# An encoder layer with product-key experts: the sums of gathered rows written as two operations over 512 columns instead of one over 1024

**Profiler page.** One profiled execution on the slowest core, in us unless ns is written; L12 is line 12 of the kernel. 1 busy time (PEld: TensorE's weight loads), 2 busy tenths in 40 slices (PEclk: granted clock), 3 DMA queues, 4 the chain that ended last, 5 costly groups with the idle time before them and its releaser, 6 DMA issues.

```text
span 3114.0 us, 43218 instructions
## 1 busy us (share of the span) xinstructions
PE 2873.2 (92%) x15980; PEld 2606.0 (84%) x15980; DVE 2169.2 (70%) x3699; ACT 1241.2 (40%) x2295; POOL 1313.9 (42%) x1038
## 2 busy tenths in 40 slices
PE   3996899999999999798989989889989999999997
PEld 3785687889999999798988889888888888788776
DVE  6456545887678787486867776555666888888887
ACT  3333553233367767243443434334432223323322
POOL 0002100000000000466866766665667888888882
PEclk9998899999999999898999989899989999999999
DMA  6420123225556565487878887777789999999996
GB/s 255 165 96 2 67 102 105 67 87 176 180 188 208 199 202 195 159 273 254 303 238 272 274 269 246 258 253 242 257 270 344 359 343 345 351 359 344 349 356 241
DMA packets 326206, 720.29 MB, mean 231 GB/s; under 512 B 41920, under 2 KB 157760, under 8 KB 324288
## 3 DMA queue, kind: packets, MB, share of 16 engines
q1 hardware_dynamic: 235968, 450.12, 41.5%
q0 software_dynamic: 90112, 268.76, 25.5%
HBM read 604.45 MB, written 114.29 MB: 231 GB/s over the span
## 4 chain that ended last, share of the span: by engine, by line
PE 56%; POOL 15%; issue 8%; DVE 3%; ACT 1%; DMA 1%; DVEq 0%; SPq 0%; ACTq 0%; POOLq 0%
PE mix L1353 46%; POOL picked_act L1779 8%; POOL rows L1786 7%; PE mix L111 5%; PE sps_all L1821 2%; PE sps_all L1839 1%; PE mix L1839 1%; ACT onehot L1552 1%; PE sps_all L1438 1%; DVE lo L101 1%; DMA rows<-in_v,eidx 0%; DVE onehot L1631 0%; DVE ys L1690 0%; DMA wq_raw<-in_w_q 0%; ACT hi L96 0%
## 5 line engine op out<-in xcount | busy, mean ns | idle before, releaser
L1779 POOL DMA_INDIRECT picked_act<-act_early,aidx x384 | 455.6, 1186 | 988.6 <-DMA act_early<-gelu 871.8
L1353 PE MATMUL mix<-a_hi,hi 128*128 128x320 f32 (+1 forms) x3072 | 836.8, 325 | 38.5 <-issue 35.6
L1353 PE MATMUL mix<-a_hi,lo 128*128 128x320 f32 (+1 forms) x3072 | 834.6, 325 | 39.7 <-issue 39.1
L1353 PE MATMUL mix<-a_lo,hi 128*128 128x320 f32 (+1 forms) x3072 | 835.0, 325 | 36.6 <-issue 35.9
L101 DVE TENSOR_TENSOR lo<-raw,hi 128x1024 fp32r<-128x1024 f32 x384 | 469.7, 1223 | 525.6 <-ACT hi L96 447.6
L1786 POOL DMA_INDIRECT rows<-in_v,eidx x512 | 649.2, 1268 | 386.0 <-DVE ys L1690 215.6
L1690 DVE SCALAR_TENSOR_TENSOR ys<-rows,coef,ys 128x1024 f32<-128x1024 f32 x504 | 630.2, 1282 | 69.7 <-DMA rows<-in_v,eidx 53.3
L1353 PEld LDWEIGHTS mix<-a_lo,hi 128*128 128x128 f32 x3072 | 553.1, 194 | 51.8 <-issue 51.6
L1353 PEld LDWEIGHTS mix<-a_hi,lo 128*128 128x128 f32 x3072 | 553.6, 194 | 49.0 <-issue 48.7
L1353 PEld LDWEIGHTS mix<-a_hi,hi 128*128 128x128 f32 x3072 | 552.7, 194 | 46.2 <-issue 42.3
L96 ACT ACTIVATE hi<-raw 128x1024 fp32r<-128x1024 f32 x384 | 404.7, 1054 | 398.0 <-PE mix L1839 335.0
(11 more groups left out here) (266 smaller groups left out, 3932.5 us busy)
## 6 DMA issues: line engine op xcount, KB each, us to landing
raw<-in_u SPq DMA_DIRECT2D x256, 512.0 KB
raw<-in_v SPq DMA_DIRECT2D x128, 512.0 KB
act_late<-gelu SPq DMA_DIRECT2D x128, 320.0 KB
act_in<-act_late SPq DMA_DIRECT2D x128, 256.0 KB
act_early<-gelu SPq DMA_DIRECT2D x128, 192.0 KB
gate_d<-free_lo SPq DMA_DIRECT2D x19, 1024.0 KB
gt<-gate_d SPq DMA_DIRECT2D x64, 256.0 KB
free_lo<-gate_d SPq DMA_DIRECT2D x64, 256.0 KB
```

Of the source, the lines that this page charges most:

```text
L1353: done = pe.matmul(dst, w, a[:, k, cols], start=first, stop=last)
L1779: pool.indirect_dma_start(out=g.picked_act[:, e:e + 1], out_offset=None, in_=act_tables[e // (EARLY * CHOSEN)], in_offset=bass.IndirectOff ...
```

**Old kernel.**

| what | value |
|---|---|
| median time | 3125.69 us |
| the profiled execution: its own time | 3115.85 us |
| its span | 3114.0 us |
| TensorE matmuls busy | 2873.2 us (92%) |
| VectorE busy | 2169.2 us (70%), 3699 instructions |
| GpSimd busy | 1313.9 us (42%), 1038 instructions |
| ScalarE busy | 1241.2 us (40%) |
| row sums, VectorE (L1690) | 504 of 1282 ns, 630.2 us |
| lo parts, VectorE (L101) | 384 of 1223 ns, 469.7 us |
| row gathers, GpSimd (L1786) | 512 of 1268 ns, 649.2 us |
| activation picks, GpSimd (L1779) | 512, 633.5 us |
| the chain that ended last | TensorE 56% of the span, GpSimd 15%, gaps without a wait ("issue") 8%, VectorE 3% |

**Computes.**

```python
s = einsum('thpd,hpnd->thpn', q, sub_keys)             # 8 heads, 2 x 128 sub-keys
... # top 16 of the 16 x 16 candidates of each head -> experts (T, 128), gates (T, 128)
def block(xb, eb, gb):
    a = gelu(einsum('td,ted->te', xb, u_tab[eb]))
    coeff = gb * a
    return einsum('te,ted->td', coeff, v_tab[eb])      # 128 rows of 1024 per token
x = x + gate2 * rmsnorm(y, g_post_ffn)
```

**Modification.** The multiply (first two rows of a token tile) and the multiply-add (the others) are each issued twice, over columns 0 to 511 and 512 to 1023. The waits stand ahead of both halves, and the second half counts the row as done. Lo parts, comparisons and every other operation stay as they are.

```diff
 HALF = 512
+HALVES = (slice(0, HALF), slice(HALF, D))
...
         dve.wait_ge(g.rows_in[e % ROWS], 16 * (e // ROWS + 1))
-        if e % CHOSEN < 2:
-            dve.tensor_scalar(sums, row, coef, None, ALU.mult).then_inc(g.rows_done, 1)
-        else:
+        if e % CHOSEN >= 2:
             dve.wait_ge(g.rows_done, e - 1)
-            dve.scalar_tensor_tensor(sums, row, coef, sums, ALU.mult, ALU.add).then_inc(g.rows_done, 1)
+        for cols in HALVES:
+            if e % CHOSEN < 2:
+                last = dve.tensor_scalar(sums[:, cols], row[:, cols], coef, None, ALU.mult)
+            else:
+                last = dve.scalar_tensor_tensor(sums[:, cols], row[:, cols], coef, sums[:, cols], ALU.mult, ALU.add)
+        last.then_inc(g.rows_done, 1)
```

**Predicted.** The prediction took TensorE to set the pace in the second sweep and, nearly always busy, in the dense stage, with about 12 us idle to win back. Some 8 us return: 3125.7 - 8 = 3118 us, range 3104 to 3134 us.

**Outcome.** Change in run time: +0.66%.

The changed kernel takes 3141.21 us in the median, the kernel before 3121.7 us in the same rounds: a ratio of 1.0066, 95% interval [1.0047, 1.0085] (42 runs of each). It is slower by 0.66%, and outside the forecast range. The ratio and its interval leave out executions in a slow state, the medians don't (of the changed kernel's 42 these are two of 4.02 and 4.08 ms, at a mean clock of 0.65, and two of 3157 us). The profiled execution took 3142.15 us, its span is 3140.4 us.

The account below looks back on a forecast made before the run.

Parts of the forecast that it names:

- That gathers wait for VectorE's running operation, and a split sum halves the wait: Dense stage: gathers wait for VectorE's running operation to end; half-length sums make each gather 0.1 us shorter, 5.3 us per tile.
- That a split sum costs VectorE 0 to 0.1 us: On VectorE, two overlapping halves cost 0 to 0.1 us more per sum, at most 50 us over 504 sums, into idle time.
- The forecast's way to a slower kernel: Halves cost 0.15 us or more per sum, TensorE waits some 0.15 us per tile: about 3145 us; slower by over 0.5%: chance 0.1.
- That a faster GpSimd gives back some 8 us of TensorE's 12 idle us: Dense stage: gathers just under TensorE's pace end VectorE's waits for rows; some 8 of about 12 idle us come back.
- That nothing happens in the second sweep: Second table sweep: TensorE sets the pace and loses time to its clock, VectorE has room; no effect expected.

**Why the prediction was wrong.**

The prediction was 3118 us (3104 to 3134), with a chance of 0.1 for slower by over 0.5%; the change made the kernel 0.66% slower (3141 us against 3122 us in the same rounds). The main cause: in the dense stage, where the last table is multiplied and GpSimd still gathers rows, shorter sums on VectorE let GpSimd issue gathers at full pace, and in such stretches TensorE's signal that a tile is done reached ScalarE late (over 0.6 us after the tile's last matmul), 26 times by 124 us together where the kernel before shows 3 such waits of 9 us. TensorE then ran out of work: 44 of its 49 idle us in the stage fell right behind a late signal, and the stage took 769 us instead of 715. A gain of 28 us in the sweep ahead of it hid half of that.

**That gathers wait for VectorE's running operation, and a split sum halves the wait: right.** A mean gather in the dense stage (2400 to 2900 us) took 1.24 us after the change and 1.35 before; 1.25 was forecast, with the share of the sums only assumed. The Trainium skill, SBUF — State Buffer, section "SBUF: two separate sides", says that VectorE and GpSimd share one pair of ports as an exclusive lock held for a whole instruction, where VectorE works in a 2-port mode, or has two inputs in SBUF while GpSimd reads it; and, of VectorE's 2-port modes, that GpSimd can't write its descriptors meanwhile. The traces agree as far as a gather is drawn out by an operation of VectorE: 0.94 us at the shortest, 1.50 and 1.80 us beside whole sums, which are fp32 with two inputs.

**That a split sum costs VectorE 0 to 0.1 us: slightly low.** Four halves follow each other in 2.73 us, two whole sums took 2.48 us: 0.13 us. It wasn't what counted. With the split kept and half of the dense stage's gathers left out, the stage took 705 us with VectorE at 604 us. With whole sums and one extra operation of a single column ahead of each, which cost VectorE as much in the dense stage (604 us busy against 602), the kernel took 3118 us, a ratio of 0.9959 to the kernel before. That run isn't clean, though: its dense stage took 742 us, 27 more than before, with gathers of 1.43 us and hardly a late signal, so VectorE's added time costs something where the gathers are slow. In the changed kernel they weren't slow, and VectorE's waits for rows were gone. The forecast's way to a slower kernel, VectorE without room and 3145 us, is therefore not the way it went; that its time came near 3141 us is chance.

**That a faster GpSimd gives back some 8 us of TensorE's 12 idle us: this step failed.** It counted GpSimd's pace as a supply that can only be too low. GpSimd's slowness had kept the gathers spaced, and so spaced they came with TensorE's signals on time. Faster by 0.1 us each, it ran ahead in stretches of four gathers per tile, and idle time of TensorE rose from 12.4 to 49.0 us in the stage, while its matmuls took 17.4 us longer at a mean clock of 0.97 instead of 1.00. Split in this stage alone, the kernel took 3186 us, 1.73% more than before. And the kernel before, with the sums of this stage cut to one column so that nothing slows a gather, had 24 late signals instead of 3 and wasn't faster at all (ratio 1.0000; TensorE's 12 idle us were all it could have won), although VectorE had 228 us less to do; its signals were late by 61 us together, 2.5 us each, which is about what is free, where the changed kernel's were late by 4.8 us each. These two runs, with the one without half of the gathers (no late signal, no loss), show that the late signals come with gathers at full pace, and that the loss comes where they are late by more than is free. That VectorE isn't needed for them shows when the gathering begins: no row is summed yet, GpSimd gathers at full pace, and in all eight traces, the kernel before among them, one signal came 27 to 29 us late, with VectorE all but idle meanwhile.

**How a late signal becomes idle time: missed, though it could be read beforehand.** ScalarE may overwrite a buffer with the next tile's hi part only after this signal. VectorE's order then puts the coefficients' lo part, which TensorE needs first, behind the lo part that is made from this hi part. The three operations take 1.06, 1.22 and 0.68 us, and a tile lasts 5.44 us, so only some 2.5 us of lateness are free.

**That nothing happens in the second sweep: wrong as well.** Split there alone, the kernel took 3085 us, 1.18% less than before. That sweep took 1099 us then, 1114 us in the changed kernel, and 1142 us before. Late signals are common there with either form of sum (29 of 125 before, 35 of 124 after), and stretches at half the clock tend to go with them: before the change 16 of 19 such stretches began soon after a tile whose signal came 4 us late or more, when TensorE had stood idle for want of work. At half the clock TensorE spent 188 us before and 133 after (in one execution of each). VectorE's bare extra operation had the same effect as the split (1097 us), so it isn't the shorter sum as such. But the changed kernel with a one-byte write between its gathers took 1148 us there, and the kernel before with its dense sums cut, untouched in this sweep, 1115 in rounds in which the kernel before as a whole was faster by 29 us. What sets the length of this sweep stays open.

**What stays open of the main cause.** Why TensorE's signal is late isn't shown. The Trainium skill, TensorE: Matmul & The Clock Gate, section "The cost: per-tile semaphore tail", has signals of matmuls queue for some 26 ns each. Here ScalarE began 0.10 us after a tile's end in the median of the stage, with one signal per tile, and up to 10.5 us after it, so such a queue is too small by far. What is shown is when it happens. Nor is it shown that pace alone decides: with seven or eight gathers in the 12 us before a tile's end some signals were late and most weren't, and leaving out half of the gathers changed their number along with their pace. An attempt to slow GpSimd directly failed, as its write of one byte fell into a gap that was there anyway, so the split at the old pace wasn't measured.

**What to carry to other kernels.**

Before an operation is shortened to let another engine through, ask what that engine does when it is let through: if it only fills buffers sooner, its bursts may cost more than its lateness did, and the old delay may have been the pacing. Look for the signal on which a late arrival hurts most, and keep work that is needed sooner from standing behind it in an engine's order. And when a change acts in two stages, make it in each alone: here +1.73% and -1.18% hid in a +0.66%.

**What the runs showed of the hardware.**

TensorE's signals to ScalarE can be late while GpSimd issues gathers at full pace: by 0.7 to 10.5 us in the changed kernel's dense stage, and by 27 to 29 us once, at the first gathers, in all eight traces. No lateness showed in 102 waits of the first sweep, ahead of the gathers.

A gather doesn't always get in at the next end of a VectorE operation. In the changed kernel one took 3.36 us. GpSimd first, then VectorE:

```profile
2600.58 3.36 POOL L1783 DMA_INDIRECT picked_act<-act_late,aidx  x1 [0.30 <-issue]
```

```profile
2600.70 0.69 DVE L1721 TENSOR_TENSOR cf<-free_lo,act_in 128x512 f32<-128x512 f32 x1
2601.30 1.22 DVE L102 TENSOR_TENSOR lo<-raw,hi 128x1024 fp32r<-128x1024 f32 x1
2602.43 0.69 DVE L102 TENSOR_TENSOR c_lo<-cf,c_hi 128x512 fp32r<-128x512 f32 x1
```

It ended 0.8 us after c_lo did, the third of three operations back to back, each of which begins before the one ahead has ended. Why it got in only there isn't shown: a sum follows c_lo as closely, at 2603.04. In the kernel before, none of the dense stage's picks took over 1.98 us.

The gap of 0.30 us between two gathers isn't idle room that a small instruction lengthens: a write of 0.12 us in it left the distance of two gathers at 1.26 us.
